# Seven products of quarter blocks in the feed-forward projections

**Profile.** The page is one execution under the profiler, slowest core; times in us unless marked ns, Lnnn a source line. Parts: engine busy times, 40 slices in busy tenths (PEclk is TensorE's granted clock), DMA queues, the critical chain, the costliest instruction groups (busy, mean ns, idle before and its releaser), DMA issues.

```text
span 2806.3 us, 32889 instructions
## 1 busy us (share of the span) xinstructions
PE 2716.9 (97%) x14083; PEld 2268.6 (81%) x14083; DVE 1474.6 (53%) x1783; ACT 900.2 (32%) x1214; POOL 80.5 (3%) x75
## 2 busy tenths in 40 slices
PE   5999999999999999999999999999999999999998
PEld 5778877678888887888888888888889789888886
DVE  6878644455444465456444464444643643744445
ACT  3444455553222224343222232222232232322221
POOL 1212000010000000000000000000000000000000
PEclk9999999999999999999999999999999999999999
DMA  7443211223333221223333233333222222233320
GB/s 269 146 145 112 76 61 61 74 62 106 105 90 90 90 90 61 91 61 107 114 94 105 90 105 91 90 93 115 90 90 91 75 70 93 78 105 99 111 90 30
DMA packets 298018, 267.95 MB, mean 95 GB/s; under 512 B 10566, under 2 KB 272976, under 8 KB 296592
## 3 DMA queue, kind: packets, MB, share of 16 engines
q1 hardware_dynamic: 294640, 256.98, 29.7%
q0 software_dynamic: 2368, 6.64, 0.7%
q10 hardware_dynamic: 864, 2.23, 0.2%
HBM read 263.72 MB, written 2.10 MB: 95 GB/s over the span
## 4 chain that ended last, share of the span: by engine, by line
PE 86%; DVE 10%; ACT 2%; issue 1%; DMA 1%; SPq 0%; DVEq 0%; ACTq 0%
PE psum L321 16%; PE psum L323 15%; PE psum L322 15%; PE psum L388 7%; PE psum L390 7%; PE psum L389 7%; PE psum L365 3%; PE psum L367 3%; PE psum L366 3%; DVE w_lo L306 2%; DVE acc L484 1%; PE psum L2305 1%; PE psum L2749 1%; DVE stat L633 1%; DVE acc L643 1%
## 5 line engine op out<-in xcount | busy, mean ns | idle before, releaser
L321 PE MATMUL psum<-h_hi,w_hi 128*128 128x512 f32 (+1 forms) x2288 | 861.0, 376 | 13.0 <-DVE h_lo L596 5.1
L323 PE MATMUL psum<-h_hi,w_lo 128*128 128x512 f32 (+1 forms) x2288 | 843.8, 369 | 0.0
L322 PE MATMUL psum<-h_lo,w_hi 128*128 128x512 f32 (+1 forms) x2288 | 843.1, 368 | 0.0
L306 DVE TENSOR_TENSOR w_lo<-w_raw,w_hi 128x2048 fp32r<-128x2048 f32 x174 | 399.7, 2298 | 240.7 <-ACT w_hi L301 231.5
L321 PEld LDWEIGHTS psum<-h_hi,w_hi 128*128 128x128 f32 x2288 | 434.6, 190 | 88.3 <-issue 17.7
L322 PEld LDWEIGHTS psum<-h_lo,w_hi 128*128 128x128 f32 x2288 | 435.0, 190 | 72.6 <-issue 5.1
L323 PEld LDWEIGHTS psum<-h_hi,w_lo 128*128 128x128 f32 x2288 | 434.1, 190 | 72.0
L484 DVE SCALAR_TENSOR_TENSOR acc<-psum,acc 128x512 f32<-128x512 f32 x416 | 280.6, 688 | 195.0 <-PE psum L390 195.0
L301 ACT ACTIVATE w_hi<-w_raw 128x2048 fp32r<-128x2048 f32 x176 | 335.0, 1908 | 102.6 <-PE psum L390 47.2
L852 DVE SCALAR_TENSOR_TENSOR f_hffn<-f_sffn,psum 128x512 f32<-128x512 f32 x88 | 60.5, 687 | 507.3 <-ACT f_sffn L820 507.3
L820 ACT ACTIVATE f_sffn<-psum 128x512 f32<-128x512 f32 x88 | 52.6, 598 | 688.3 <-PE psum L323 688.3
(11 more groups left out here) (382 smaller groups left out, 3428.2 us busy)
## 6 DMA issues: line engine op xcount, KB each, us to landing
w_raw<-in_ffn_w_in SPq DMA_DIRECT2D x176, 512.0 KB, 5.1
w_raw<-in_ffn_w_out SPq DMA_DIRECT2D x88, 512.0 KB, 4.4
w_raw<-in_ret_w_in SPq DMA_DIRECT2D x48, 512.0 KB, 4.6
ada_raw<-in_ada_w SPq DMA_DIRECT2D x32, 512.0 KB, 4.9
w_raw<-in_odd_w_in SPq DMA_DIRECT2D x32, 512.0 KB, 5.0
w_raw<-in_even_w_in SPq DMA_DIRECT2D x24, 512.0 KB, 7.2
w_raw<-in_gla_w_in SPq DMA_DIRECT2D x24, 512.0 KB, 4.8
ada_first<-in_ada_w SPq DMA_DIRECT2D x8, 1024.0 KB, 9.6
```

What stands on the lines that cost most here:

```text
L306: k.nc.vector.tensor_tensor(k.lo(n), k.w_raw[:, buffer(n), :], k.hi(n).bitcast(F32), SUB).then_inc(*k.up("w_lo", n))
L321: k.nc.tensor.matmul(out, ws, xs, start=first, stop=False)
L322: k.nc.tensor.matmul(out, ws, xl, start=False, stop=False)
L323: return k.nc.tensor.matmul(out, wl, xs, start=False, stop=last)
```

**Timings so far.**

| what | before |
|---|---|
| time, median of 3 runs (lowest to highest) | 2809.47 us (2804.25 to 2809.68) |
| time of the profiled execution | 2807.75 us |
| its span | 2806.3 us |
| granted TensorE clock, mean | 0.991 |
| TensorE (PE) busy | 2716.9 us, 97% |
| VectorE (DVE) busy | 1474.6 us, 53% |
| ScalarE (ACT) busy | 900.2 us, 32% |
| GpSimd (POOL) busy | 80.5 us, 3% |
| chain of work that ended last, by engine | PE 86%, DVE 10%, ACT 2% |
| 1450.0 to 1481.5 us, inside stage ffn01 | PE 31.50, DVE 13.74, ACT 7.20, POOL 0.00 us busy, granted clock 1.00 |

**Reference program.**

```python
def swiglu(x, w_in, w_out):
    gate, up = jnp.split(x @ w_in, 2, axis=-1)
    return (jax.nn.silu(gate) * up) @ w_out
...
        h = layer_norm(DN_ALPHA * h + 0.5 * swiglu(h, ffn_w_in[i, 0], ffn_w_out[i, 0]), ln_g[i, 0], ln_b[i, 0])
```

**Patch.** From the third round on (SEVEN = 2) the two products gate and up of a piece are no longer 48 matmuls of 512 columns. The piece is taken as four quarter blocks (gate or up, by input features 0 to 511 or 512 to 1023), the activations as four blocks (the same halves of the features, by tokens 0 to 255 or 256 to 511), and seven products of block sums are formed in the place of eight products of blocks. Each product is 4 x 3 = 12 matmuls of 256 columns. GpSimd forms the four sums S1 to S4 of weight blocks of each piece, VectorE the four sums T1 to T4 of activation blocks once per stage (T1 in the place of the block B12); ScalarE and VectorE split them. VectorE puts the results together from the products in banks 0 to 3. The output pieces and the first two rounds keep their matmuls. The tables of the GLA stage's resets lend their place to the hidden tile, and GpSimd writes them anew. The diff, cut to its core:

```diff
+PRODUCTS = (("A11", "B11", 0), ("S2", "T2", 1), ("S1", "T1", 2), ("S3", "T3", 3),
+            ("A12", "B21", 1), ("S4", "B22", 2), ("A22", "T4", 3))
...
+def tensor_seven(k, stage, r, s):
+    pe, n, prior = k.nc.tensor, AT[stage, "ab"[s], r], before_seven(stage, r, s)
+    pe.wait_ge(*k.at("w_lo", n))
+    for x, (a, b, bank) in enumerate(PRODUCTS):
+        if x < 4:
+            event = ("f_p1", "f_c11", "f_c12", "f_c21")[x]
+            pe.wait_ge(*(k.at(event, prior) if prior else k.at("f_h", (stage, r - 1, 1))))
+        else:
+            pe.wait_ge(*k.at(("f_u", "f_e", "f_g")[x - 4], (stage, r, s)))
+        if x == 1 and not prior:
+            pe.wait_ge(*k.at("t_lo", (stage, "T3")))
+        if x == 2 and not prior:
+            pe.wait_ge(*k.at("t_lo", (stage, "T1")))
+        (wh, wl), (xh, xl) = w_block(k, n, a), h_block(k, stage, b)
+        for kk in range(4):
+            w = slice(kk * P, (kk + 1) * P)
+            ins = three(k, k.bank[bank][:, 0:256], wh[:, w], wl[:, w], xh[:, kk, :], xl[:, kk, :],
+                        kk == 0, kk == 3)
+        if x < 6:
+            ins.then_inc(*k.up("f_p", (stage, r, s, x)))
+    ins.then_inc(*k.up("used", n))
...
+def vector_t_sum(k, stage, x):
+    ve = k.nc.vector
+    out = t_sum(k, x).rearrange("p a (b n) -> p (a b) n", n=256)
+    plus, minus = {"T1": ("B11", "B12"), "T2": (None, "B22"), "T4": (None, "B21"), "T3": ("B22", "B12")}[x]
+    mh, ml = (y.bitcast(F32) for y in h_block(k, stage, minus))
+    if plus:
+        ph, pl = (y.bitcast(F32) for y in h_block(k, stage, plus))
+        ve.tensor_tensor(out, ph, mh, SUB).then_inc(*k.dve.up())
+        ve.wait_ge(*k.dve.at())
+        ve.tensor_tensor(out, out, pl, ADD).then_inc(*k.dve.up())
+    else:
+        source = t_sum(k, "T1" if x == "T2" else "T2").rearrange("p a (b n) -> p (a b) n", n=256)
+        ve.scalar_tensor_tensor(out, source, -1.0, mh, MULT, SUB).then_inc(*k.dve.up())
+    ve.wait_ge(*k.dve.at())
+    ve.tensor_tensor(out, out, ml, SUB).then_inc(*k.up("t_sum", (stage, x)))
...
+def gpsimd_sums(k, stage, r, s):
+    po, n, prior = k.nc.gpsimd, AT[stage, "ab"[s], r], before_seven(stage, r, s)
+    po.wait_ge(*k.at(f"loaded{buffer(n)}", n))
+    if prior:
+        po.wait_ge(*k.at("w_s", AT[stage, "ab"[prior[2]], prior[1]]))
+    else:
+        po.wait_ge(*k.at("t_lo", (stage, "T3")))
+    a11, a12, a21, a22 = (raw_block(k, n, half, c) for c in range(2) for half in range(2))
+    po.tensor_tensor(sum_block(k, "S1"), a21, a22, ADD).then_inc(*k.pool.up())
+    po.wait_ge(*k.pool.at())
+    po.tensor_tensor(sum_block(k, "S2"), sum_block(k, "S1"), a11, ADD).then_inc(*k.pool.up())
+    po.tensor_tensor(sum_block(k, "S3"), a11, a21, ADD).then_inc(*k.pool.up())
+    po.wait_ge(*k.pool.at())
+    po.tensor_tensor(sum_block(k, "S4"), sum_block(k, "S2"), a12, ADD).then_inc(*k.up("sums", n))
...
+def scalar_unit_s(k, n):
+    sc, (stage, what, r) = k.nc.scalar, PIECES[n]
+    sc.wait_ge(*k.at("sums", n))
+    if what == "a" and r > SEVEN:
+        sc.wait_ge(*k.at("f_p", (stage, r - 1, 1, 1)))
+    sc.activation(w_blocks(k, n, "S", 4)[0], k.sums, ACT.Copy).then_inc(*k.up("u_hi", (n, "S")))
...
+def scalar_unit_a1(k, n):
+    sc, (stage, what, r) = k.nc.scalar, PIECES[n]
+    if what == "b":
+        sc.wait_ge(*k.at("f_p", (stage, r, 0, 1)))
+    elif r > SEVEN:
+        sc.wait_ge(*k.at("f_p", (stage, r - 1, 1, 4)))
+    sc.activation(wide_view(w_blocks(k, n, "A1", 2)[0]), a1_raw(k, n), ACT.Copy).then_inc(*k.up("u_hi", (n, "A1")))
...
+def vector_unit_a22(k, n):
+    ve = k.nc.vector
+    ve.wait_ge(*k.at("u_hi", (n, "A22")))
+    hi, lo = (wide_view(x) for x in w_blocks(k, n, "A22", 1))
+    ve.tensor_tensor(lo, raw_block(k, n, 1, 1), hi.bitcast(F32), SUB)
...
+def vector_unit_s(k, n, half):
+    ve, x = k.nc.vector, slice(half * 2 * T, (half + 1) * 2 * T)
+    ve.wait_ge(*k.at("u_hi", (n, "S")))
+    hi, lo = (w[:, x] for w in w_blocks(k, n, "S", 4))
+    ins = ve.tensor_tensor(lo, k.sums[:, x], hi.bitcast(F32), SUB)
+    if half:
+        ins.then_inc(*k.up("w_s", n))
...
+def vector_unit_a1(k, n):
+    ve = k.nc.vector
+    ve.wait_ge(*k.at("u_hi", (n, "A1")))
+    hi, lo = (wide_view(x) for x in w_blocks(k, n, "A1", 2))
+    ve.tensor_tensor(lo, a1_raw(k, n), hi.bitcast(F32), SUB).then_inc(*k.up("w_lo", n))
...
+def vector_mid(k, stage, r, s, x):
+    ve, key = k.nc.vector, (stage, r, s)
+    u, c22, e, p1 = k.f_c[stage][:, 0, :], k.f_c[stage][:, 1, :], k.f_h[:, s, HALF[1]], k.f_h[:, s, HALF[0]]
+    ve.wait_ge(*k.at("f_p", key + (x + 1,)))
+    if x == 0:
+        ve.wait_ge(*k.at("f_p1", key))
+        ve.tensor_tensor(u, p1, k.bank[1][:, 0:256], ADD).then_inc(*k.up("f_u", key))
+    elif x == 1:
+        ve.wait_ge(*k.at("f_u", key))
+        ve.tensor_tensor(e, u, k.bank[2][:, 0:256], ADD).then_inc(*k.up("f_e", key))
+    else:
+        ve.wait_ge(*k.at("f_e", key))
+        ve.tensor_tensor(c22, e, k.bank[3][:, 0:256], ADD)
+        ve.tensor_tensor(u, u, k.bank[3][:, 0:256], ADD).then_inc(*k.up("f_g", key))
...
+def vector_c11(k, stage, r, s):
+    ve, key, p1 = k.nc.vector, (stage, r, s), k.f_h[:, s, HALF[0]]
+    ve.wait_ge(*k.at("f_p", key + (4,)))
+    ve.tensor_tensor(p1, p1, k.bank[1][:, 0:256], ADD).then_inc(*k.up("f_c11", key))
...
+def vector_c12(k, stage, r, s):
+    ve, key, e = k.nc.vector, (stage, r, s), k.f_h[:, s, HALF[1]]
+    ve.wait_ge(*k.at("f_p", key + (5,)))
+    ve.tensor_tensor(e, e, k.bank[2][:, 0:256], ADD).then_inc(*k.up("f_c12", key))
...
+def vector_products(k, stage, r, s):
+    ve, key, c = k.nc.vector, (stage, r, s), k.f_c[stage]
+    ve.wait_ge(*k.at("used", AT[stage, "ab"[s], r]))
+    ve.wait_ge(*k.at("f_g", key))
+    ve.tensor_tensor(c[:, 0, :], c[:, 0, :], k.bank[3][:, 0:256], ADD).then_inc(*k.up("f_c21", key))
+    ve.wait_ge(*k.at("f_c21", key))
+    for t, event in enumerate(("f_x1", "f_x2")):
+        ve.wait_ge(*k.at(event, key))
+        x = k.f_h[:, s, HALF[t]]
+        ins = ve.scalar_tensor_tensor(x, x, -0.5, c[:, t, :], MULT, MULT)
+    ins.then_inc(*k.up("f_h", key))
...
+def scalar_first(k, stage, r, s):
+    sc = k.nc.scalar
+    sc.wait_ge(*k.at("oh_lo", (stage, r - 1, s)))
+    sc.wait_ge(*k.at("f_p", (stage, r, s, 0)))
+    sc.activation(k.f_h[:, s, HALF[0]], k.bank[0][:, 0:256], ACT.Copy).then_inc(*k.up("f_p1", (stage, r, s)))
...
+def scalar_products(k, stage, r, s):
+    sc, key = k.nc.scalar, (stage, r, s)
+    for t in range(2):
+        sc.wait_ge(*k.at(("f_c11", "f_c12")[t], key))
+        x = k.f_h[:, s, HALF[t]]
+        sc.activation(x, x, ACT.Silu).then_inc(*k.up(("f_x1", "f_x2")[t], key))
...
         for s, what in enumerate("ab"):
             n = AT[stage, what, r]
+            if r >= SEVEN:
+                tensor_seven(k, stage, r, s)
+                continue
             pe.wait_ge(*k.at("w_lo", n))
-            if r > 1:
-                pe.wait_ge(*k.at("f_h", (stage, r - 1, s)))
             project_pair(k, n, 2 * s, 2 * s + 1).then_inc(*k.up("used", n))
...
 def scalar_ffn(k, stage):
...
+    for r in range(SEVEN, ROUNDS):
+        last = r == ROUNDS - 1
+        scalar_piece(k, AT[stage, "o", r - 1])
+        scalar_first(k, stage, r, 0)
+        scalar_unit_a1(k, AT[stage, "b", r])
+        scalar_products(k, stage, r, 0)
+        scalar_hidden_split(k, stage, r, 0)
+        if not last:
+            n = AT[stage, "a", r + 1]
+            scalar_unit_a22(k, n)
+            scalar_first(k, stage, r, 1)
+            scalar_unit_s(k, n)
+        else:
+            scalar_first(k, stage, r, 1)
+            scalar_piece(k, AT[stage, "o", r])
+        scalar_products(k, stage, r, 1)
+        if last:
+            sc.preload_act_table_set(EXP_LN)
+        scalar_hidden_split(k, stage, r, 1)
+        if not last:
+            scalar_unit_a1(k, n)
+            n = AT[stage, "b", r + 1]
+            scalar_unit_a22(k, n)
+            scalar_unit_s(k, n)
+        elif B != "end":
+            scalar_piece(k, HEAD[B][0])
+            scalar_piece(k, HEAD[B][1])
...
 def vector_ffn(k, stage):
     ve, B = k.nc.vector, FFN_NEXT[stage]
     vector_piece(k, AT[stage, "a", 1])
-    for r in range(ROUNDS):
-        n = AT[stage, "b", r]
-        oh = ffn_oh(k, stage, r)
-        vector_hidden(k, stage, r, 0)
-        vector_next(k, AT[stage, "a", r])
-        vector_split(k, 0, k.f_h[stage][:, 0, :], (stage, r, 0), *oh)
-        vector_hidden(k, stage, r, 1)
-        for j in range(8):
-            if 0 < r < ROUNDS - 1:
-                vector_out(k, AT[stage, "o", r - 1], j, r == 1)
-            if j == 1:
-                vector_split(k, 1, k.f_h[stage][:, 1, :], (stage, r, 1), *oh)
-        vector_next(k, n)
-        if r < ROUNDS - 1:
+    ve.wait_ge(*k.at("h_lo", (stage, 1, 3)))
+    vector_t_sum(k, stage, "T1")
+    ve.wait_ge(*k.at("t_sum", (stage, "T1")))
+    vector_t_sum(k, stage, "T2")
+    vector_t_rest(k, stage, "T2")
+    vector_hidden(k, stage, 0, 0)
+    vector_piece(k, AT[stage, "b", 1])
```

(246 more changed lines are left out.)

**Predicted.** TensorE was taken to bound a feed-forward stage, by its matmuls' spacing. From 2809 us, less 57 of TensorE's saving, plus 18 of stalls and 16 at stage entries, came 2786 us, between 2752 and 2830, faster with 0.68.

**Outcome.** The edit cost 1.6% of the run time.

The kernel became slower: 2852.01 us against 2809.56 us, a ratio of 1.016 (95% interval 1.0144 to 1.0175), 42 us more (medians of four executions each). The prediction had 2786 us.

What follows compares the result with a forecast made beforehand.

Steps and rivals of the forecast that it cites:

- TensorE's saving: Feed-forward rounds from the third on: TensorE's matmuls take 31.0 us instead of 32.7; 36 such rounds give 57 us.
- The stall in each round: Feed-forward rounds from the third on: 0.5 us of stall allowed a round, 18 us in all.
- 25.3 were forecast: VectorE's work in a seven-product round, summed from single instruction times: 25.3 of 31.0 us, in a fixed order.
- The entry of a stage: Each stage's first seven-product piece waits after some 16 us of VectorE activation sums: 4 us a stage, 16 us in all.
- The way to slower that was named: GpSimd's strided sums take 2 us each, or VectorE's small operations cost more; accumulations 2.5 us late a round: about 2858 us.

**Why the prediction was wrong.**

The forecast was faster, 2786 us; measured were 2852 us. The main cause is the block sums that the change put on GpSimd: with them cut to an eighth of their columns everywhere, all else as it is and the rest of the sums left out, the kernel took 2775.73 us, 76 us less than the change and 33 us less than the kernel before. In each round behind a stage's entry these sums hold up VectorE, and TensorE waits 1.1 us for an accumulation that comes late by it; at each entry the sums themselves come late, and TensorE waits three times, 9.6 to 10.2 us in all.

A round's length is taken here from its first output matmul to that of the next round. The first of a stage's nine such distances holds the entry into the seven products; the other eight are called later rounds.

- *TensorE's saving.* The forecast was 31.0 us a round in the place of 32.7, because 256 columns cost 0.12 us and 512 columns 0.227. That holds: with the accumulations moved ahead in VectorE's order, and the full work done, a later round takes 31.08 us, and 32.64 in the kernel before.
- *The stall in each round, forecast at 0.5 us.* This term, an allowance without a working, failed: a later round takes 32.51 us, so the stall eats 1.4 of the 1.6 us. The forecast priced VectorE's instructions one by one from a trace in which GpSimd stood still in these stages. Run beside GpSimd's sums, those with both inputs in SBUF wait: the two multiplications that form the hidden tile took 1.96 us in round 4 of stage ffn01 instead of 0.76 beside fills that read nothing, and the split behind them 1.00 instead of 0.69. They stand ahead of the first accumulation, whose bank TensorE needs, and it waits 1.12 us. With GpSimd's sums cut short in the later rounds alone a round fell to 31.27 us and the kernel to 2811.27 us; with fills that read nothing, in 1.38 us each, to 31.28 and 2809.73 us; and with the sums in full but the first four accumulations moved ahead of the weight remainders, to 31.08 and 2809.55 us. So it is contention, and the place in VectorE's order that it falls on, not a lack of VectorE time: 25.36 us of a round of 32.48 were busy, and 25.3 were forecast. That the two agree is luck: with the later sums cut short the same instructions took 23.42 us, so the forecast had their work 2 us too long, and the measured time holds 2 us in which they were blocked.
- *The entry of a stage, forecast at 4 us.* This term, without a working too, failed by more: the distance that holds the entry is 44.59 us and was 32.64. The forecast counted the activation sums on VectorE but not the chain behind them: GpSimd's first sums wait, in its program order, behind the load of the layer norm's rows, which waits for T1's remainder; VectorE's accumulations stand behind the remainders of those sums; and TensorE waits 6.12 us. Two more waits follow (2.43 and 1.62 us in stage ffn01), and matmuls at a lower clock. With the first sums alone cut short the distance is 35.84 us and the kernel takes 2822.66 us. With only the load of the norm's rows put behind the first sums it takes 2839.02 us, so that place is part of it; how the rest divides between the sums' length and the contention is open. What is left of the entry when all sums are short (35.24 against 31.29 us in a later round) has the size of the forecast's 4 us, but by another way: the forecast had the first piece of seven products wait, and here 2.4 us of it is a wait of the output matmuls ahead of that piece, for an accumulation that stands behind the remainder of the short sums.
- *The way to slower that was named*, accumulations 2.5 us late in each round and 2858 us, comes near in its time and in one of its two reasons: VectorE's small operations did cost more. GpSimd's sums did not: 1.36 us on the mean of the first of the four, where 2 us were feared. That its 2858 us comes so near is in part luck: TensorE waits 1.1 us in a round and not 2.5, so only half of the loss arose in the rounds, and the other half is paid once a stage.

The two failed terms make up the 66 us of the miss, to within 1 us: 32 rounds that saved 0.13 us each and not 1.1 (31 us), and four first rounds that lost 12 us each and not some 3, which is 4 us less the saving of 1.1 (36 us).

**What to carry to other kernels.**

Where work moves to GpSimd, the rows of a trace in which it stood still don't price the instructions that will run beside it: look which of VectorE's have both inputs in SBUF, and what waits behind them in its order. Here it was enough to move what another engine waits for ahead of them, which was worth 42 us with the blocked time still there, as that time cost only by what stood behind it. And at the start of a phase follow each new chain through every engine's program order, since a wait that an instruction doesn't need itself still holds it when it stands behind one that does.

**What the runs showed that was not expected.**

TensorE's clock fell with its longer waits. The windows view of the kernel after, around the first output of ffn01 (the granted clock is the number before the DMA share):

```profile
1337.00:1344.00 7.00, 0.88 (x3) 0.48 (x2) 2.36 (x4) 3.38 (x3) 2.59 (x3) 0.77 0.06 21
1343.50:1347.60 4.10, 4.08 (x10) 3.22 (x11) 4.10 (x6) 0.00 (x0) 2.18 (x2) 0.51 0.02 5
...
1347.60:1353.00 5.40, 5.40 (x44) 5.26 (x43) 2.78 (x3) 1.12 (x1) 4.17 (x3) 1.00 0.68 191
```

After the wait of 6.12 us, which ended at 1343.52 us, the granted clock is 0.51, the lower level of 1.2 GHz, for about 4 us, and 512-column matmuls start 0.43 us apart; then it is 1.00 again. Nine matmuls cost 0.2 us more each, some 1.8 us on top of the wait. In ffn01 it fell once more around the next waits (0.60 on the mean of 1356.50 to 1365.00 us). The wait of 1.12 us in each later round left the granted clock of its round at 1.00.

Contention went both ways: GpSimd's sums of 512 elements took from 1.261 to 3.212 us; the one of 3.20 us in ffn01 ran while VectorE formed the remainder of an output piece of 2048 elements.
